# An earlier turn of x and decay sums in the rounded type, in a two-block transformer kernel

### What does this kernel compute?

```python
h = rms_norm(x, norm_mix_w[i])
proj = h @ w_in[i]
...
gate_logit = (gate_lr @ w_gla_gate_up[i] + b_gla_gate[i]).astype(jnp.float32)
log_a = (jax.nn.log_sigmoid(gate_logit) / GLA_GATE_TAU).reshape(B, T, GLA_HEADS, GLA_DK)
...
b = jnp.cumsum(to_chunks(log_a), axis=3)      # within chunks of 64 rows
b_last = b[:, :, :, -1:, :]
q_dec = qc * jnp.exp(b)
k_inv = kc * jnp.exp(-b)
k_to_end = kc * jnp.exp(b_last - b)
```

### What was edited?

- Two more products of ones at the start (9 for 7).
- The turn of x's second 256 columns, which lay between the two halves of the first chunk, comes directly behind that of the first 256, in the place of two products of ones.
- For the sums with `tri_gt`, ScalarE rounds the mask and `LA` to float32r (`tri_gt_r`, `LAH`), VectorE makes the rest (`LAL`), and TensorE sums two rounded products for each 128 rows instead of one full product. The sums with `tri_le` stay as they were.

```diff
@@ -221,14 +221,17 @@
         bgb = sb("bgb", [P, GLA_KW], at=late_b + 6144)
         tri_le = sb("tri_le", [P, P], at=late_a + 9216)
         tri_gt = sb("tri_gt", [P, P], at=late_a + 9728)
+        tri_gt_r = sb("tri_gt_r", [P, P], F32R, at=late_b + 4096)
         WG = sb("WG", [P, KT, RANK], at=late_b + 8192)
 
         wgu_r = sb("wgu_r", [3 * 2 * RANK, GLA_KW], F32R, at=o1)
+        LAH = sb("LAH", [P, TB, GLA_KW], F32R, at=o1)
         EN = sb("EN", [P, GLA_HEADS, T], at=o1)
         AT = sb("AT", [P, TB * GLA_HEADS, P], at=o1 + 4096)
         BIAS = sb("BIAS", [P, HEADS, 3 * P], at=o1 + 8192)
         o2 = o1 + 32768
         gl_r = sb("gl_r", [3 * 2 * RANK, T], F32R, at=o2)
+        LAL = sb("LAL", [P, TB, GLA_KW], F32R, at=o2)
         EB = sb("EB", [P, GLA_HEADS, T], at=o2)
         KE = sb("KE", [P, TB, GLA_KW], at=o2 + 4096)
         QD = sb("QD", [P, GLA_HEADS, T], at=o2 + 8192)
@@ -367,6 +370,7 @@
         masks_r, sp_high, sp_split = sem("masks_r"), sem("sp_high"), sem("sp_split")
         gate_half, gl_hi, up_hi, up_lo = sem("gate_half"), sem("gl_hi"), sem("up_hi"), sem("up_lo")
         gl_lo = sem("gl_lo")
+        la_hi, la_lo, tri_round = sem("la_hi"), sem("la_lo"), sem("tri_round")
         m_ready = sem("m_ready")
         weighted, scaled_act, scaled_dve = sem("weighted"), sem("scaled_act"), sem("scaled_dve")
         inv_both, gnw_in = sem("inv_both"), sem("gnw_in")
@@ -589,8 +593,6 @@
                         pe.matmul(o, H[:, kt + k, cols], WH[:, s, k], start=begin, stop=False)
                         pe.matmul(o, H[:, kt + k, cols], WL[:, s, k], start=False, stop=False)
                         mm = pe.matmul(o, L[:, kt + k, cols], WH[:, s, k], start=False, stop=end)
-                    if n == 0 and k == 0:
-                        turn(x_cols, G_X1, [1], x_landed, True)
                 mm.then_inc(chunk_used, 1)
 
             def tile(H, L, nk, base, j0, a, count, it=None, per=0, each=1, kt0=0, between=None, groups=None, into=acc):
@@ -689,7 +691,7 @@
                     pe.matmul(acc_bank(2)[:, 0:P], neg_ones[:], neg_ones[:], start=True, stop=True)
 
             pe.wait_ge(ones_set, 1)
-            keep_busy(7)
+            keep_busy(9)
             pe.wait_ge(masks, 1)
             def turn_convs(q):
                 if q != 5:
@@ -720,7 +722,7 @@
                 if k == 0:
                     pe.wait_ge(norm_first, 16)
                     pe.transpose(acc_bank(3)[:, 0:KT], norm_rows[0:KT, :], ident[0:KT, 0:KT]).then_inc(vec_turned, 1)
-            keep_busy(2)
+            turn(x_cols, G_X1, [1], x_landed, True)
             tile(AH, AL, KT, C_IN1, 0, 0, A_IN1, groups=G_X1, between=turn_next)
 
             def turn_four(m, block_of, bank):
@@ -756,8 +758,11 @@
                 elif s == DECAY_SLOT:
                     pe.wait_ge(masks, 5)
                     pe.wait_ge(la_done, 1)
+                    pe.wait_ge(tri_round, 1)
+                    pe.wait_ge(la_lo, 1)
                     for tb in range(TB):
-                        mm = pe.matmul(tp[:, tb, :], tri_gt[:], LA[:, tb, :], start=True, stop=True)
+                        pe.matmul(tp[:, tb, :], tri_gt_r[:], LAH[:, tb, :], start=True, stop=False)
+                        mm = pe.matmul(tp[:, tb, :], tri_gt_r[:], LAL[:, tb, :], start=False, stop=True)
                     mm.then_inc(end_full, 1)
                 elif s == DECAY_SLOT + 1:
                     for tb in range(TB):
@@ -1268,6 +1273,12 @@
                 elif s == LOG_SLOT + 1:
                     act.wait_ge(softplus, 1)
                     act.activation(LG[:], LG[:], ACT.Ln, bias=1.0).then_inc(softplus, 1)
+                elif s == DECAY_SLOT - 3:
+                    act.wait_ge(masks, 5)
+                    act.wait_ge(logit_full, 1)
+                    act.activation(tri_gt_r[:], tri_gt[:], ACT.Copy).then_inc(tri_round, 1)
+                    act.wait_ge(la_done, 1)
+                    act.activation(LAH[:], LA[:], ACT.Copy).then_inc(la_hi, 1)
                 elif s == DECAY_SLOT:
                     act.wait_ge(end_full, 1)
                     for tb in range(TB):
@@ -1755,6 +1766,9 @@
                 elif s == LOG_SLOT + 2:
                     dve.wait_ge(softplus, 2)
                     dve.tensor_tensor(LA[:], LM[:], LG[:], ALU.subtract).then_inc(la_done, 1)
+                elif s == DECAY_SLOT - 2:
+                    dve.wait_ge(la_hi, 1)
+                    dve.tensor_tensor(LAL[:], LA[:], LAH[:].bitcast(F32), ALU.subtract).then_inc(la_lo, 1)
                 elif s == DECAY_SLOT + 2:
                     dve.wait_ge(end_exp, 1)
                     dve.tensor_tensor(KE[:], KE[:], P1[:, :, KG_COL:KG_COL + GLA_KW], ALU.mult).then_inc(ke_done, 1)
```

### What did one profiled run look like?

How to read it: one execution, slowest core, us unless ns; L and a number is a source line. 1 busy time by engine, 2 the same in 40 slices (tenths; PEclk the granted TensorE clock), 3 DMA queues, 4 the chain that set the end, 5 groups by cost and what they waited for, 6 DMA issues and landing times.

```text
span 2593.5 us, 35909 instructions
## 1 busy us (share of the span) xinstructions
PE 2583.0 (100%) x12518; PEld 2153.0 (83%) x12518; DVE 1511.6 (58%) x1865; ACT 1307.9 (50%) x1719; POOL 83.6 (3%) x96
## 2 busy tenths in 40 slices
PE   9999999999999999999999999999999999999998
PEld 7887788888888888888887888888888888888887
DVE  5657656777777754455667665465545454544444
ACT  5455546555555543355645466434544544454443
POOL 2000000111111100000000000000000000000000
PEclk9999999999999999999999999999999999999999
DMA  7755555665565555555555545655566656556554
GB/s 233 218 155 155 163 188 172 193 193 187 188 191 186 188 197 194 195 201 189 181 173 158 164 154 158 193 192 185 175 197 190 187 188 191 186 189 208 195 193 156
DMA packets 301381, 479.63 MB, mean 185 GB/s; under 512 B 15474, under 2 KB 124132, under 8 KB 301024
## 3 DMA queue, kind: packets, MB, share of 16 engines
q1 hardware_dynamic: 299296, 471.66, 56.7%
q0 software_dynamic: 1808, 6.33, 0.8%
q10 hardware_dynamic: 176, 0.27, 0.1%
HBM read 476.10 MB, written 2.10 MB: 184 GB/s over the span
## 4 chain that ended last, share of the span: by engine, by line
PE 99%; DMA 0%; DVE 0%; ACT 0%; ACTq 0%; issue 0%; DVEq 0%
PE acc L589 25%; PE acc L591 25%; PE acc L590 25%; PE acc L889 12%; PE acc L882 6%; PE tp L619 1%; PE tp L682 1%; PE tp L664 1%; PE tp L674 0%; PE tp L1081 0%; PE tp L728 0%; PE tp L1020 0%; PE tp L1008 0%; DMA X<-in_x_dram 0%; PE tp L742 0%; PE acc L1118 0%
## 5 line engine op out<-in xcount | busy, mean ns | idle before, releaser
L1592 DVE TENSOR_TENSOR WL<-WR,WH 128x1024 fp32r<-128x1024 f32 x890 | 1102.2, 1239 | 980.9 <-ACT WH L1136 979.7
L1136 ACT ACTIVATE WH<-WR 128x1024 fp32r<-128x1024 f32 x890 | 942.4, 1059 | 1162.1 <-PE acc L591 986.5
L589 PE MATMUL acc<-WH,A 128*128 128x512 f32 x1328 | 524.8, 395 | 0.7 <-DVE WL L1670 0.7
L591 PE MATMUL acc<-WH,A 128*128 128x512 f32 x1328 | 518.0, 390 | 0.0
L590 PE MATMUL acc<-WL,A 128*128 128x512 f32 x1328 | 517.6, 390 | 0.0
L889 PE MATMUL acc<-A,WH 128*128 128x512 f32 x1408 | 336.4, 391 | 0.0
L889 PEld LDWEIGHTS acc<-A,WH 128*128 128x128 f32 x1408 | 258.7, 188 | 49.9
L589 PEld LDWEIGHTS acc<-WH,A 128*128 128x128 f32 x1328 | 249.7, 188 | 54.4 <-issue 3.8
L591 PEld LDWEIGHTS acc<-WH,A 128*128 128x128 f32 x1328 | 249.5, 188 | 52.7
L590 PEld LDWEIGHTS acc<-WL,A 128*128 128x128 f32 x1328 | 249.9, 188 | 50.1 <-issue 0.2
L589 PE MATMUL acc<-WH,BH 128*128 128x512 f32 x688 | 268.3, 390 | 0.0
(11 more groups left out here) (313 smaller groups left out, 1977.9 us busy)
## 6 DMA issues: line engine op xcount, KB each, us to landing
WR<-in_w_in_dram SPq DMA_DIRECT2D x199, 512.0 KB, 3.6
WR<-in_w_ffn_up_dram SPq DMA_DIRECT2D x176, 512.0 KB, 4.1
WR<-in_w_ffn_down_dram SPq DMA_DIRECT2D x176, 512.0 KB, 4.3
WR<-in_w_ffn_in_dram SPq DMA_DIRECT2D x176, 512.0 KB, 3.5
WR<-in_w_out_dram SPq DMA_DIRECT2D x64, 512.0 KB, 3.5
WR<-in_w_in_dram SPq DMA_DIRECT2D x65, 256.0 KB, 3.0
WR<-in_w_ple_gate_dram SPq DMA_DIRECT2D x32, 512.0 KB, 4.3
WR<-in_w_branch_a_dram SPq DMA_DIRECT2D x16, 512.0 KB, 3.5
```

The lines of the kernel that those rows point to most:

```text
L589: pe.matmul(o, H[:, kt + k, cols], WH[:, s, k], start=begin, stop=False)
L591: mm = pe.matmul(o, L[:, kt + k, cols], WH[:, s, k], start=False, stop=end)
L1136: act.activation(WH[:, n % RING], WR[:, n % RING], ACT.Copy).then_inc(hi_done, 1)
L1592: dve.tensor_tensor(WL[:, n % RING], WR[:, n % RING], WH[:, n % RING].bitcast(F32), ALU.subtract).then_inc(lo_done, 1)
```

### What were the times without the change?

| what | before |
|---|---|
| time of 3 runs, median | 2595.35 us |
| profiled execution: time, span | 2595.24 us, 2593.5 us |
| TensorE (PE), busy share of the span | 2583.0 us, 100% |
| VectorE (DVE), ScalarE (ACT) | 1511.6 us, 58%; 1307.9 us, 50% |
| PE's idle time that another engine or a DMA ended | 1.1 us (the ones set), 1.0 us (x by DMA), 0.7 us (WL by VectorE) |
| first transposes of x on PE; first product with weights | 5.52 us; 7.78 us |
| products of ones from 6.81 us | 4 records, next work at 7.78 us |
| DMA of x: issue of the first and second piece | 0.83 us and 1.84 us |
| DMA of x, issue to landing, min/median/max to 16 us | 4.6/5.6/7.6 us |
| LA on VectorE | 77.2 us, for 1.22 us |
| granted TensorE clock, every stretch | 1.00 |

### Did it help?

About level: a run takes 0.12% less time than it did.

The changed kernel takes 2591.98 us, the median of 22 runs (2591.72 to 2592.24). The kernel before takes 2595.28 us beside it (22 runs, 2593.99 to 2595.8). That is 3.30 us or 0.13% less; the ratio is 0.9988 with a 95% interval of 0.9982 to 0.9993. The span of the profiled execution is 2590.5 us for 2593.5, 3.0 us less. The profiled execution of the changed kernel (2592.24 us) is one of its two slowest of 22, 0.26 us above the median, while that of the kernel before (2595.24 us) lies at its median; so the timelines account for 3.0 us of the 3.30.

What follows compares the result with a forecast made beforehand. TensorE was taken to bound the kernel where the change acts. Earlier turn 1.4, faster pace 0.6 and rounded decay sums 0.8 us sum to 2.8 us gained, giving 2592.5 us, range 2591.4 to 2593.8.

Steps and rivals of the forecast that it cites:

- TensorE bounds the kernel, so a gain stays: Whole span: TensorE waits only 2.8 us, all in the opening; a microsecond gained there or later reaches the end.
- The two more products of ones cost nothing and let the faster pace come sooner: Opening: two more products, 0.48 us each, fill TensorE's idle gap before x; faster pace counted 0.6 us, at most 1.1.
- The turn is free in the new place, and takes the wait for VectorE's split with it: Opening: turned before the first product, free if x has landed (6.4 to 7.4 us); second chunk gains 1.4 us.
- Rounded sums gain 0.8 us: Decay sums: four full-precision records take 1.88 us, four rounded products 0.92 us; gain 0.8 us.
- The roundings fit into idle time: Decay sums: splits, some 1.1 us on ScalarE and 1.2 us on VectorE, done by about 84 us, ahead of 85.6.
- The way to a slower kernel, x landing late with TensorE idle ahead of its first product: Opening: x's second columns land at 9.4 us, second chunk starts 0.7 us later; 2596.4 us, chance of slower 0.02.

### Why was the prediction right, and where it was off?

The kernel became 3.30 us faster by medians (3.0 us by the spans of the profiled executions); 2.8 us and 2592.5 us were forecast, and 2591.98 us was measured. The main cause is the opening: of the 3.0 us, 2.15 were won before the second weight chunk, which starts at 11.03 us instead of 13.18, and 0.86 in the decay sums. The 2.15 us have two causes. The earlier turn of x's second 256 columns takes 0.35 us out of the first chunk and shortens the way from there to the second by 0.94 us, 0.70 of it a wait. The products of ones that reach to the arrival of x take the slow pace off the first chunk, 0.91 us. The first product itself starts 0.05 us later.

- **TensorE bounds the kernel, so a gain stays.** Right. The lead of TensorE was 2.15 us at the second chunk, 2.12 us at the decay sums and 2.98 us behind them, and 3.0 us at the end. Its waits on others came to 1.6 us in the changed kernel, all in the opening, and 2.8 us before.
- **The two more products of ones cost nothing and let the faster pace come sooner.** Right in kind; this is the term that was mis-sized. 0.6 us were counted, with 1.1 as the bound, and neither size was worked out from the distances of the starts. In the two timelines the first chunk's twelve products take 2.84 us for 3.75, that is 0.91 us. By medians, taking the two products back out of the changed kernel cost 1.31 us (2593.29 us), which is above the bound, and putting them alone into the kernel before won 1.06 us (2594.31 us). With TensorE idle for about 1 us ahead of x, the ten runs of the changed kernel with seven products of ones spread over 1.57 us, and two of them were as quick as the changed kernel itself; the kernels without the gap spread over 0.43 to 0.66 us. The gap is the cause, not the number of products: seven that started 1.1 us later and left no gap gave 2592.08 us, like nine.
- **The turn is free in the new place, and takes the wait for VectorE's split with it.** Right. It started at 6.84 us, inside the 6.4 to 7.4 us that had been worked out from the transfers, and the 0.70 us wait was gone. The margin was small: the turn's weight load waited 0.22 us for x. That cost nothing, as TensorE stood idle for a further 0.33 us behind the turn until VectorE had x's low part for the first product. With the two ones products alone, the wait stayed at 0.70 us, so it hangs on the place of the turn. The size was right too: 1.4 us were forecast without the pace. Two kernels without the gap show it, the kernel before with nine products of ones and the changed one. Their second chunks start at 12.31 and 11.03 us, 1.28 us apart; by medians they are 2.33 us apart (2594.31 to 2591.98), and less 0.86 us for the sums that is 1.47. Between two kernels with the gap, where times spread, the medians gave 1.07 us (2594.36 to 2593.29).
- **Rounded sums gain 0.8 us.** Right: 0.86 us in the timelines, 0.87 us with the sums changed alone, 1.01 us by the median of that kernel. Four rounded products take 0.91 us, so by the 0.86 us gained the two full-precision ones had held TensorE for about 1.8 us. The Trainium skill's page "FP8 and Floating Point Precision", section "TensorE Precision Notes", counts four passes through the array for a true FP32 product. About 0.9 us for each full-precision product against 0.23 us for a rounded one is nearly four times as long, which agrees.
- **The roundings fit into idle time.** Right: the low part of the log decays was done at 81.77 us, 1.7 us ahead of its use, and ScalarE and VectorE were still idle for 0.51 and 0.36 us before their next weight chunk.
- **The way to a slower kernel, x landing late with TensorE idle ahead of its first product,** did not occur: x's second columns were there at 6.83 us and not at 9.4. Between the turn and the first product TensorE waited 0.33 us, for VectorE, and the products behind were quick.

The slow first products keep the pace of the lower level of TensorE's clock. In the kernel before and in the changed one with the gap put back, products of 512 columns start 0.42 to 0.43 us apart up to about 9.2 us or a little later, then 0.23 to 0.24 apart: 512 columns in 0.43 us is 1.2 GHz. Ahead of this TensorE had been busy from 1.15 to 4.5 us, idle for 1.0 us, and busy again from 5.5 us. The gap did not make a quick engine slow; it put off the rise. The records of the ones products at the start last 0.42 us in every kernel, the slow pace; in the kernel before with nine of them the last ones, ahead of the first weights, come down to 0.27 us. Without the gap the faster pace comes before the first product with weights: the four transposes of x's second columns, from 6.8 us, take 0.66 us in the changed kernel and 1.11 us with the gap put back. That it is the clock is read from the pace alone. The granted clock does not show it; in the stretch of the slow products of the kernel with the gap put back, the table of busy times (columns: stretch, us, busy time of PE, PEld, DVE, ACT and POOL with instructions, PEclk, DMA share, GB/s) says 1.00:

```profile
7.70:9.10 1.40, 1.40 (x5) 1.17 (x4) 1.27 (x3) 1.40 (x4) 0.00 (x0) 1.00 1.08 408
```

The Trainium skill's page "TensorE: Matmul & The Clock Gate", section "Wait — 56ns, not 53.3ns?", states start distances of 426.7 ns for 512 columns on a cold array and 215.7 ns on a warm one. The first agrees with the 0.42 to 0.43 us here; the second is a little shorter than the 0.23 us measured.

What stays open is how much idle time ahead of x the pace bears, since only gaps of about 1.0 us and of 0.2 us or none were run; whether it is the idle time as such or the break in an unbroken run that counts, as both went together; and why two of ten runs with the gap escaped its cost, since each kernel left one timeline only.

### What carries over to other kernels?

Let products that bring TensorE to its faster pace reach to the arrival of the first real data: here an idle microsecond between them and the data cost 1.06 to 1.31 us by medians, in slow products, and made the times of a kernel spread. Work that feeds another engine's chain belongs ahead of TensorE's own long work as soon as its data is there: the turn was 0.35 us of TensorE, but its place also held 0.70 us of wait. Where TensorE bounds, a full-precision product with a mask that needs no low part (here zeros and one value, a power of two) can be two rounded ones, if two other engines have time for the split, here 1.3 us on ScalarE and 1.2 us on VectorE.

### What did the runs show that was not expected?

- The idle gap costs steadiness as well as time: kernels with it spread over 2.26 us (before, 31 runs), 1.57 us and 1.18 us (10 runs each), those without it over 0.52 us (22 runs), 0.43 us and 0.66 us (10 runs each).
- The two more products of ones were worth more on top of the other two changes (1.31 us by medians) than alone (1.06 us). The runs with the gap spread by more than the difference, and no cause of it is shown.
- The earlier turn came close to being too early: its weight load waited 0.22 us for x's second columns, which were there at 6.83 us.
- The granted clock read 1.00 over 1.4 us in which products of 512 columns started 0.42 us apart or more.
